# Gate matrix of the dense expert tiles in three parts (32, 32 and 64 key rows) instead of four of 32, and gathered rows spread evenly

### Which function is being tuned?

```python
act = gelu(einsum('cd,ced->ce', xc, u_tab[ic])) * gc      # ic: 128 expert numbers of each token, gc: their gates
out = einsum('ce,ced->cd', act, v_tab[ic])                # u_tab, v_tab: 16384 x 1024, float32
```

### Which lines change?

The gate matrix is built in parts of 32, 32 and 64 key rows. The first two fill one buffer of 64 rows, the same size as the two buffers of before. The third, 64 rows wide, is laid out group by group; group k goes into the two key rows freed by steps 2k and 2k+1, and the last two groups into spare memory. It is built in steps 31 to 59. A group of the third part has the same 24 matmuls, each 64 columns wide. `weigh` needs two calls for steps 64 and later. `rows_by` becomes 512 rows over steps 5 to 126 in equal shares; the routing of tile 1 ends at step 4 instead of 6 to allow that. Buffers of the final norm move.

```diff
-QI = 32
+QI = 64
+PARTS = ((0, 32), (32, 32), (64, 64))
+SPARE = 2
 GROUPS = ND // GRP
-NPART = NKEY // QI
+NPART = len(PARTS)
...
 def rows_by(i):
-    return max(0, min(EARLY, (i - 7) * EARLY // 88)) + max(0, min(ROWS - EARLY, (i - 95) * (ROWS - EARLY) // 31))
+    return max(0, min(ROWS, (i - 5) * ROWS // 121))
 
 def groups_by(i):
-    return min(NPART * GROUPS, GROUPS + GROUPS * (i // QI) + min(GROUPS, (i % QI + 1) * 8 // 7))
+    if i < 32:
+        return GROUPS + min(GROUPS, (i + 1) * 8 // 7)
+    n = min(GROUPS, (i - 31) * 8 // 7)
+    return 2 * GROUPS + (min(n, (i + 1) // 2) if (i + 1) // 2 < GROUPS - SPARE else n)
...
-ROUTE_STEPS = {1: (0, 6), 2: (40, 54)}
+ROUTE_STEPS = {1: (0, 4), 2: (40, 54)}
...
-        gmat = at(SB - 2 * QI * ND, 2 * QI, ND)
+        gmat = at(SB - QI * ND, QI, ND)
+        late = at(gmat.offset, GROUPS, QI, GRP)
...
+        spare = at(edd.offset, SPARE, QI, GRP)
...
                 if i == 100:
                     sp.wait_ge(S("x_out"), 32)
-                    sp.wait_ge(S("a_ok"), (NPART - 1) * QI)
-                    sp.dma_start(xr, spill).then_inc(S("ld_xr"), 16)
+                    sp.wait_ge(S("a_ok"), QI)
+                    sp.wait_ge(S("one_mm"), NPART * GROUPS)
+                    sp.dma_start(at(cand.offset, 4, D), spill[:, 0:4, :]).then_inc(S("ld_xr"), 16)
+                    sp.dma_start(xr[4], spill[:, 4, :]).then_inc(S("ld_xr"), 16)
...
+                w = PARTS[g // GROUPS][1]
                 for c in range(GRP):
                     for k in range(3):
-                        m = pe.matmul(ps[:, 6 + g % 2, QI * c:QI * c + QI], one_j[:, g % 2, :, c], one_i[g % 2][:, k, :, c],
+                        m = pe.matmul(ps[:, 6 + g % 2, w * c:w * c + w], one_j[:, g % 2, :, c], one_i[w][g % 2][:, k, :, c],
                                       start=(k == 0), stop=(k == 2))
...
-                if q >= 2:
-                    act.wait_ge(S("a_ok"), QI * (q - 1))
-                A(gmat[:, QI * (q % 2):QI * (q % 2) + QI, GRP * k:GRP * k + GRP], ps[:, 6 + g % 2, 0:QI * GRP].rearrange("p (t i) -> p i t", i=QI),
-                  ACT.Copy).then_inc(S("g_ev"), 1)
+                lo, w = PARTS[q]
+                if q < 2:
+                    to = gmat[:, lo:lo + w, GRP * k:GRP * k + GRP]
+                elif k < GROUPS - SPARE:
+                    act.wait_ge(S("a_ok"), 2 * k + 2)
+                    to = late[:, k, :, :]
+                else:
+                    to = spare[:, k - (GROUPS - SPARE), :, :]
+                A(to, ps[:, 6 + g % 2, 0:w * GRP].rearrange("p (t i) -> p i t", i=w), ACT.Copy).then_inc(S("g_ev"), 1)
...
-                rown.do(V.tensor_tensor(same_i[:, 0, :, :], iota8[:, 0, QI * q:QI * q + QI, :], col(0, QI), ALU.is_equal))
+                lo, w = PARTS[q]
+                rown.do(V.tensor_tensor(same_i[:, 0, 0:w, :], iota8[:, 0, lo:lo + w, :], col(0, w), ALU.is_equal))
                 rown.settle()
-                V.tensor_tensor(one_i[g % 2], same_i.to_broadcast([P, 3, QI, GRP]),
-                                slot5[:, 2:5, d, c:c + GRP].unsqueeze(2).to_broadcast([P, 3, QI, GRP]), ALU.mult).then_inc(S("one_ok"), 1)
+                V.tensor_tensor(one_i[w][g % 2], same_i[:, :, 0:w, :].to_broadcast([P, 3, w, GRP]),
+                                slot5[:, 2:5, d, c:c + GRP].unsqueeze(2).to_broadcast([P, 3, w, GRP]), ALU.mult).then_inc(S("one_ok"), 1)
...
-                dve.wait_ge(S("g_ev"), GROUPS * (i // QI + 1))
-                V.tensor_tensor(sgel[:, i % SBUFS, :], sgel[:, i % SBUFS, :], gmat[:, i % (2 * QI), :], ALU.mult).then_inc(S("a_ok"), 1)
+                dve.wait_ge(S("g_ev"), GROUPS * (min(i // 32, 2) + 1))
+                v = sgel[:, i % SBUFS, :]
+                if i < QI:
+                    V.tensor_tensor(v, v, gmat[:, i, :], ALU.mult).then_inc(S("a_ok"), 1)
+                else:
+                    n = (GROUPS - SPARE) * GRP
+                    w = v[:, 0:n].rearrange("p (g c) -> p g c", c=GRP)
+                    V.tensor_tensor(w, w, late[:, 0:GROUPS - SPARE, i - QI, :], ALU.mult)
+                    w = v[:, n:ND].rearrange("p (g c) -> p g c", c=GRP)
+                    V.tensor_tensor(w, w, spare[:, :, i - QI, :], ALU.mult).then_inc(S("a_ok"), 1)
```

More of the change, by code:

```diff
@@ L313, in program @@
         edd = tk0(2, 3, SLOTS)
+        spare = at(edd.offset, SPARE, QI, GRP)
+        assert edd.offset + SPARE * QI * GRP <= hv.offset + 3 * DR
         hbias = at(rw.at_ + DR, 2 * DR)[0:1, :]
@@ L324, in program @@
         half = lambda v, *dims: v.bitcast(mybir.dt.bfloat16).rearrange("p (a b c) -> p a b c", a=dims[0], b=dims[1], c=dims[2])
+        junk = hr(D).bitcast(mybir.dt.bfloat16).rearrange("p (a b) -> p a b", b=D)
+        one_j_at = hr.at_
         one_j = half(hr(2 * P * GRP // 2), 2, P, GRP)
-        one_i = [half(hr(3 * QI * GRP // 2), 3, QI, GRP) for _ in range(2)]
-        same_i = half(hr(QI * GRP // 2), 1, QI, GRP)
+        one_i_at = [hr(3 * QI * GRP // 2).offset, gates.offset]
+        one_i = {w: [half(at(v, 3 * w * GRP // 2), 3, w, GRP) for v in one_i_at] for w in (32, 64)}
+        assert gates.offset + 3 * QI * GRP // 2 <= gmat.offset
+        same_i = half(tk(QI * GRP // 2), 1, QI, GRP)
         iota8 = half(hr(P * GRP // 2), 1, P, GRP)
         slot5 = half(hr(5 * ND // 2), 5, 2, P)
-        junk = hr(D).bitcast(mybir.dt.bfloat16).rearrange("p (a b) -> p a b", b=D)
         us = [at(x.offset + i * D, KD, P) for i in range(UB)]
         vs = [at(x.offset + (UB + i) * D, D) for i in range(VB)]
-        xr = at(gmat.offset, NT, D)
-        fnorm = at(gmat.offset + NT * D, D)
-        yo = [at(gmat.offset + (NT + 1 + t if t < 2 else QI * ND // D + t - 2) * D, D) for t in range(NT)]
+        xr = [at(cand.offset + t * D, D) for t in range(4)] + [at(one_j_at, D)]
+        fnorm = at(one_j_at + D, D)
+        tmp_y = [at(one_j_at + 2 * D, D)] * 2 + [at(gmat.offset + t * D, D) for t in range(3)]
+        assert one_j_at + 3 * D <= hr.end and cand.offset + 4 * D <= sif.offset
         ring_at = SB - WBUF * KD * 512
@@ L541, in _ @@
                 dst = y_prompt[0] if t == 0 else y_sample[0, P * (t - 1):P * t, :]
-                sp.dma_start(dst, yo[t]).then_inc(S("out_state"), 16)
+                sp.dma_start(dst, xr[t]).then_inc(S("out_state"), 16)
             sp.wait_ge(S("out_state"), 16 * (16 + NT))
@@ L1464, in gates_out @@
                 q, k = divmod(g, GROUPS)
-                if q >= 2:
-                    act.wait_ge(S("a_ok"), QI * (q - 1))
-                A(gmat[:, QI * (q % 2):QI * (q % 2) + QI, GRP * k:GRP * k + GRP], ps[:, 6 + g % 2, 0:QI * GRP].rearrange("p (t i) -> p i t", i=QI),
-                  ACT.Copy).then_inc(S("g_ev"), 1)
+                lo, w = PARTS[q]
[7 more added lines that the diff above has]
+                A(to, ps[:, 6 + g % 2, 0:w * GRP].rearrange("p (t i) -> p i t", i=w), ACT.Copy).then_inc(S("g_ev"), 1)
             def fin_square(t):
                 act.wait_ge(S("x2_ok"), 2 * NLT + t + 1)
-                A(yo[t], xr[:, t, :], ACT.Square, accum_out=stat[:, t:t + 1]).then_inc(S("n2_sq"), 1)
+                A(tmp_y[t], xr[t], ACT.Square, accum_out=stat[:, t:t + 1]).then_inc(S("n2_sq"), 1)
             def fin_root(t):
@@ L2176, in one_hots @@
                     dve.wait_ge(S("one_ok"), g)
-                rown.do(V.tensor_tensor(same_i[:, 0, :, :], iota8[:, 0, QI * q:QI * q + QI, :], col(0, QI), ALU.is_equal))
+                lo, w = PARTS[q]
+                rown.do(V.tensor_tensor(same_i[:, 0, 0:w, :], iota8[:, 0, lo:lo + w, :], col(0, w), ALU.is_equal))
                 rown.settle()
-                V.tensor_tensor(one_i[g % 2], same_i.to_broadcast([P, 3, QI, GRP]),
-                                slot5[:, 2:5, d, c:c + GRP].unsqueeze(2).to_broadcast([P, 3, QI, GRP]), ALU.mult).then_inc(S("one_ok"), 1)
+                V.tensor_tensor(one_i[w][g % 2], same_i[:, :, 0:w, :].to_broadcast([P, 3, w, GRP]),
+                                slot5[:, 2:5, d, c:c + GRP].unsqueeze(2).to_broadcast([P, 3, w, GRP]), ALU.mult).then_inc(S("one_ok"), 1)
             def weigh(i):
                 dve.wait_ge(S("gel_ok"), i + 1)
-                dve.wait_ge(S("g_ev"), GROUPS * (i // QI + 1))
-                V.tensor_tensor(sgel[:, i % SBUFS, :], sgel[:, i % SBUFS, :], gmat[:, i % (2 * QI), :], ALU.mult).then_inc(S("a_ok"), 1)
+                dve.wait_ge(S("g_ev"), GROUPS * (min(i // 32, 2) + 1))
[8 more added lines that the diff above has]
+                    V.tensor_tensor(w, w, spare[:, :, i - QI, :], ALU.mult).then_inc(S("a_ok"), 1)
             def fin_sum(t):
                 if t == 0:
-                    dve.wait_ge(S("ld_xr"), 32)
+                    dve.wait_ge(S("ld_xr"), 48)
                 if t == 2:
@@ L2198, in fin_sum @@
                     of = h2[:, t, :]
-                rown.do(V.tensor_tensor(yo[t], of, g2bc[:, min(t, 1), :], ALU.mult))
+                rown.do(V.tensor_tensor(tmp_y[t], of, g2bc[:, min(t, 1), :], ALU.mult))
```

(11 more changed lines are left out.)

### What did one profiled run look like?

One profiled execution on the slowest core, in us unless ns is written; L12 is line 12 of the kernel. 1 busy time (PEld: TensorE's weight loads), 2 busy tenths in 40 slices (PEclk: granted clock), 3 DMA queues, 4 the chain that ended last, 5 costly groups with the idle time before them and its releaser, 6 DMA issues.

```text
span 2484.3 us, 44050 instructions
## 1 busy us (share of the span) xinstructions
PE 2243.3 (90%) x18266; PEld 1564.2 (63%) x18266; DVE 1750.3 (70%) x3439; ACT 464.8 (19%) x984; POOL 953.8 (38%) x775
## 2 busy tenths in 40 slices
PE   6999979687887879979998899999999999998997
PEld 4555547476677734434887677766776677765664
DVE  1111264266888876767998877898999888876767
ACT  2111234144443401010222110000001000000101
POOL 0000000001556614435310036666665677764652
PEclk9999979789989979999997699999999999999999
DMA  8341120501678638778840169999999999999997
GB/s 326 136 169 68 66 87 3 191 23 62 216 243 270 227 125 315 247 280 294 342 177 18 42 246 370 391 375 400 409 384 364 409 409 409 404 401 411 409 409 292
DMA packets 163936, 647.03 MB, mean 260 GB/s; under 512 B 21062, under 2 KB 21958, under 8 KB 158298
## 3 DMA queue, kind: packets, MB, share of 16 engines
q0 software_dynamic: 110592, 402.70, 43.0%
q1 hardware_dynamic: 53146, 241.52, 25.2%
HBM read 635.50 MB, written 8.65 MB: 259 GB/s over the span
## 4 chain that ended last, share of the span: by engine, by line
PE 59%; DVE 13%; DMA 13%; issue 6%; POOL 5%; ACT 3%; SPq 0%; DVEq 0%; POOLq 0%; ACTq 0%
PE ps L1126 9%; PE ps L1137 9%; DMA arena<-in_peer_v,arena 8%; PE ps L613 7%; PE ps L1148 5%; PE ps L1102 4%; DMA arena<-in_peer_u,arena 4%; POOL arena L2326 3%; PE ps L1052 2%; PE ps L1009 2%; PE ps L1042 2%; PE ps L1067 2%; POOL arena L2314 2%; PE ps L617 2%; DVE arena L2147 2%
## 5 line engine op out<-in xcount | busy, mean ns | idle before, releaser
L1137 PE MATMUL ps<-arena 128*128 128x512 f32 x1024 | 466.7, 599 | 24.3 <-DVE arena L2186 24.2
L1126 PE MATMUL ps<-arena 128*128 128x256 f32 x2048 | 479.5, 389 | 0.0
L2326 POOL DMA_INDIRECT arena<-in_peer_u,arena x256 | 337.3, 1318 | 348.7 <-DVE arena L1940 186.8
L1126 PEld LDWEIGHTS ps<-arena 128*128 128x128 f32 x2048 | 392.2, 195 | 68.6 <-issue 19.5
L2326 POOL DMA_INDIRECT arena<-in_peer_v,arena x256 | 299.7, 1171 | 204.6 <-DVE arena L2147 145.3
L2147 DVE SCALAR_TENSOR_TENSOR arena<-arena 128x1024 f32<-128x1024 f32 x252 | 315.4, 1282 | 79.6 <-DMA arena<-in_peer_v,arena 78.6
L2314 POOL DMA_INDIRECT arena<-in_peer_u,arena x128 | 170.0, 1328 | 480.5 <-DVE arena L1940 313.9
L1137 PEld LDWEIGHTS ps<-arena 128*128 128x128 f32 x1024 | 195.1, 192 | 224.2 <-issue 217.4
L2142 DVE SCALAR_TENSOR_TENSOR arena<-arena 128x1024 bf16<-128x1024 f32 x256 | 303.9, 1222 | 45.4 <-DMA arena<-in_peer_u,arena 44.4
L1148 PEld LDWEIGHTS ps<-arena 128*128 128x128 bf16 x3072 | 205.5, 158 | 69.5 <-issue 46.9
L1148 PE MATMUL ps<-arena 128*128 128x32 bf16 x3072 | 208.2, 243 | 23.3 <-DVE arena L2179 22.3
(11 more groups left out here) (364 smaller groups left out, 3021.9 us busy)
## 6 DMA issues: line engine op xcount, KB each, us to landing
arena<-in_uT SPq DMA_DIRECT2D x128, 512.0 KB, 6.7
arena<-in_peer_v SPq DMA_DIRECT2D x128, 512.0 KB, 6.8
arena<-in_w_ada SPq DMA_DIRECT2D x12, 2048.0 KB, 12.9
arena<-in_peer_wq SPq DMA_DIRECT2D x12, 2048.0 KB, 9.1
arena<-in_w_in SPq DMA_DIRECT2D x6, 2048.0 KB, 8.2
arena<-in_w_out SPq DMA_DIRECT2D x4, 2048.0 KB, 9.8
arena<-in_peer_u,arena POOLq DMA_INDIRECT x384, 11.4
arena<-in_peer_v,arena POOLq DMA_INDIRECT x384, 10.8
```

The source lines that it names most:

```text
L1126: m = pe.matmul(ps[:, 4 + i % 2, 0:ND], us[i % UB][:, k, :], hTd[:, k, :], start=(k == 0), stop=(k == KD - 1))
L1137: m = pe.matmul(ps[:, 2 * r + c, :], sgel[:, i % SBUFS, P * r:P * r + P], vs[i % VB][:, 512 * c:512 * c + 512], start=(i == 0), stop=(i == ...
L2326: pool.indirect_dma_start(gring[:, n % RING, :], None, a[("peer_u", "peer_v")[e]][0], bass.IndirectOffsetOnAxis(ap=ids[:, t, m:m + 1], axi ...
```

### What were the times without the change?

| | us |
|---|---|
| median of 3 runs (lowest, highest) | 2481.71 (2473.99, 2482.2) |
| profiled execution, its own time | 2486.11 |
| span of the profile | 2484.3 |
| PE busy | 2243.3 (90%) |
| DVE busy | 1750.3 (70%) |
| POOL busy (issues the gathers) | 953.8 (38%) |
| ACT busy | 464.8 (19%) |

### What happened to the run time?

New time over old: 1.0238, so slower.

| | before | after |
|---|---|---|
| median, us (lowest to highest) | 2481.95 (2473.99 to 2484.82) | 2542.56 (2534.1 to 2547.68) |
| span of the profile, us | 2484.3 | 2544.2 |

The changed kernel is slower: ratio 1.0238, 95% interval 1.0215 to 1.0261, about 60 us.

The account below looks back on a forecast made before the run. It took TensorE, VectorE or the queues to limit by stretch, and the queues alone from step 60. Sum: 10 us for late rows + 2 for wider work - 3 returned = 9 us more, 2490 us, range 2464 to 2506.

Parts of the forecast that it names:

- Wider matmuls: Steps 31 to 60: wider matmuls add up to 10 us on TensorE; with VectorE's extra work, 2 us on the end.
- From 1740 to 1900 us VectorE was said to be the limit: Kernel before, 1740 to 1900 us: VectorE alone limits, busy 155.29 of 160 us.
- The wide groups were to cost VectorE 17 us more and the slower rows to take 10 off: Steps 31 to 60, VectorE: wide groups cost an estimated 17 us more, slower rows take 10 us off.
- 32 groups less: Steps 64 to 92: 32 of 128 gate groups go, 768 matmuls of about 68 ns, 52 us of TensorE.
- Step 60 was put near 1942 us: Kernel before: step 60 stands near 1942 us, with 240 rows done.
- 8 rows more: At step 60 after the change: 232 rows done, 8 more left, 4.2 MB, 10 us at 409 GB/s.
- From step 60 the queues alone: Changed kernel, from step 60: the queues alone set the end.
- only about 3 us of the freed gate work: Steps 64 to 92: queues nearly full anyway; only the gap of 405 and 407 to 409 GB/s returns, about 3 us.
- If TensorE had set the pace there: Strongest opposing case, 1980 to 2220 us: TensorE sets the pace, 52 us return less 10 for wider matmuls, 2440 us.

Follow-up runs that it names:

- run 24: Not a follow-up run: "had run 24" says that TensorE had executed 24 spaced gate matmuls ahead of 1949 us in the changed kernel.

### Why was the prediction wrong?

The main cause of the 60 us: a 64-column gate matmul takes 127 ns of TensorE where a 32-column one takes 69, because its columns stand 16 bytes apart in memory; 768 such matmuls are 97.3 us, all in steps 31 to 63, where TensorE sets the pace. When the same matmuls read adjacent columns of the same buffer they took 66 ns, and the kernel 2493.36 us in place of 2542.56: 49 of the 60 us came back. With half of the columns of each wide matmul left out it took 2497.76 us.

- Wider matmuls were to add up to 10 us on TensorE, and together with VectorE's extra work 2 us on the end. This is the step that failed: the term was far too small. The 768 wide matmuls cost 97.3 us; at the 69 ns of narrow ones it would be 53 us, so they add 44 us. Nearly all of it lay on the path: from step 32 to 63 TensorE of the kernel before had only 4.7 of 279.1 us idle, and that of the changed kernel was busy 331.64 of 332 us. The chain of work that ended last, followed back from the last instruction, is 98% TensorE from 1690 us to the last gate group, with 9.8 us a step with one group, where the queues would need 8.0 (3.27 MB at 409 GB/s).
- From 1740 to 1900 us VectorE was said to be the limit: a misreading that goes with it. In that row of the kernel before TensorE was busy 157.37 of 160 us, more than VectorE with 155.29. So the stage that the columns were moved to had next to no room on TensorE, and even 10 us more would have found only 4.7 us idle.
- The wide groups were to cost VectorE 17 us more and the slower rows to take 10 off. What the two leave cost little, as forecast: with adjacent reads, and all VectorE calls as changed, steps 32 to 63 took 281.4 us against 279.1 before.
- 32 groups less were to take 52 us off TensorE: right for the groups that go, but the gate work as a whole went only from 208.2 to 200.4 us, 8 us less, as the wide matmuls took the rest back.
- Step 60 was put near 1942 us, and 2 us later after the change. Its call of `weigh` started at 1932 us in the kernel before, about a step sooner than read, and at 1984 us in the changed one, 52 us later.
- 8 rows more were to be left, for 10 us: right in size. At step 64 it was 9 rows, and the last stretch is 12 us longer. But these microseconds are not simply to be had back: with the old row schedule alone 2530.05 us were measured, about 11 us better, while with half of the columns and the old schedule it took 2500.56 us, no better than with half of the columns alone. VectorE then had 12 us more work in steps 32 to 63, and these steps took 12 us longer.
- From step 60 the queues alone were to set the end, and only about 3 us of the freed gate work to return there: right in kind. The queues move 406 GB/s from step 64 to the end both before and after, while TensorE's busy time falls from 478 of 494 us to 454 of 512. With the old row schedule, so with as many rows left as before, the way from step 64 to the last step took 499.1 us against 500.9: under 2 us came back.
- If TensorE had set the pace there, the time was to be 2440 us: that did not come, by the same number.

The direction was forecast, but from the late rows alone, which make 12 of the 60 us. The wide matmuls, which decide the outcome, stood in the sum with at most 2 us. With adjacent reads the kernel is still 11.6 us above the kernel before (0.46%). Its trace shows where: 2.3 us in steps 32 to 63 and 9.5 us from step 64 to the last step, 510.4 against 500.9 us, where the nine late rows would take 11.5 us. The old row schedule brought that stretch down to 499 us in both runs that had it. The run with adjacent reads and the old rows was not made; with half of the columns the old rows gave nothing in all.

### What carries over to other kernels?

What a small matmul costs can hang on how its moving operand (the columns that are streamed through) lies in memory as much as on the count of matmuls: here 64 columns took 127 ns spaced and 66 ns adjacent. Before you merge small matmuls into wider ones, divide busy time by count for two widths, and look at the step between columns. Work that is moved ahead of its use is free only where the engine that does it has slack in the new place; here it left steps in which the queues were the limit anyway and came to steps in which TensorE was. And a layout that suits the reader can cost the writer more than it saves.

### What did the runs show of the hardware?

- Columns 16 bytes apart: 24 matmuls of 64 columns take 2.88 us in the chain of work that ended last, which is 120 ns each, 1.9 ns a column; adjacent ones take 1.43 us, 60 ns. By busy time over count it is 127 against 66 ns. At 32 columns the spacing hardly shows (69 ns apart; 57.8 us over 891, or 65 ns, adjacent), and 64 adjacent columns cost no more than 32, so that a kernel with narrow matmuls gives no warning. The Trainium skill says on the page "SBUF — State Buffer", section "Door 1: The DMA port swizzle", that SBUF has 16-byte lines, that each access that crosses to a new line pays a penalty, and that bf16 can be strided for free up to 8 elements. The penalty agrees with the 120 against 60 ns, as at 16 bytes every column lies in a line of its own; if the last part is read as a step of 8 elements, the measurement decides against it, since that is the step that cost twice the time here.
- The spaced matmuls did not follow TensorE's granted clock. Two stretches inside spaced groups of the changed kernel, one at 2.4 and one at 1.2 GHz (a granted clock of 1.00 and 0.50). The columns are start and end, length, busy time and instructions of PE, PEld, DVE, ACT and POOL, granted clock, DMA share and GB/s:

```profile
1827.60:1833.40 5.80, 5.80 (x50) 5.80 (x49) 3.88 (x11) 0.60 (x1) 2.65 (x3) 1.00 0.93 326
1905.40:1908.30 2.90, 2.90 (x26) 2.90 (x25) 2.90 (x4) 0.61 (x1) 1.04 (x1) 0.50 0.02 7
```

So 24 took 2.9 us at either level, while the 16 float32 matmuls of `hidden` that follow such a fall took 5.1 to 5.4 us, and 3.46 otherwise.

- A strided bf16 write of VectorE grew far more than a strided read of TensorE. With the operand stored so that its columns lie side by side, VectorE wrote 1536 elements in 7.01 us against 0.96, and 768 in 3.54 against 0.56, 4.6 ns an element with neighbours 128 and 64 bytes apart.
- The granted clock fell more often in the changed kernel. Stretches of 6 us, columns as above (0.77, 0.66 and 0.72 are mixtures of the two levels):

```profile
1896.00:1902.00 6.00, 6.00 (x23) 3.97 (x22) 5.93 (x5) 0.66 (x2) 0.00 (x0) 1.00 0.26 86
1902.00:1908.00 6.00, 6.00 (x49) 5.72 (x48) 5.93 (x5) 0.61 (x1) 0.74 (x1) 0.77 0.29 89
1908.00:1914.00 6.00, 6.00 (x21) 4.79 (x20) 5.90 (x11) 0.83 (x2) 4.74 (x4) 0.66 0.66 212
1914.00:1920.00 6.00, 6.00 (x33) 4.28 (x32) 6.00 (x7) 0.15 (x1) 4.12 (x4) 1.00 0.95 340
...
1949.00:1955.00 6.00, 6.00 (x22) 4.84 (x21) 6.00 (x7) 0.98 (x2) 4.48 (x6) 0.72 0.97 354
```

Where it fell between 1902 and 1908 us TensorE was in a run of 48 spaced gate matmuls without a gap in its busy time; ahead of 1949 us it had run 24. Between 1690 and 1984 us the chain has seven groups of 16 float32 matmuls of 5.1 to 5.4 us; three stand behind 48 gate matmuls in a row and four behind 24. The mean clock over steps 31 to 63 is 0.95; with adjacent reads it is 0.98, as before the change. The float32 matmuls of `hidden` took 131.9 us for 519 with the spaced reads and 122.7 us for 528 with adjacent ones, an estimated 11 us for the same count. How much of the 49 us that came back is the clock's is not shown apart, nor that the gate matmuls bring the fall about.
